# Two projection steps per attention step, moving blocks of 384 and 384 columns for 512 and 256, three projection accumulators with one value bank, and reordered first loads and last down projection

### What is the reference?

```python
def trunk(x, mem, ...):
    for l in range(DEPTH):                       # DEPTH = 2
        x = x + token_mixer(rms_norm(x, g_mix[l]), ...)
        x = x + cross_attention(rms_norm(x, g_cross[l]), mem, ...)
        x = x + conv_ffn(rms_norm(x, g_ffn[l]), ...)
    return rms_norm(x, g_final)

def token_mixer(h, w_in, sink, g_oa, g_ob, w_out, cos, sin):
    qa, ka, va, qb, kb, vb = jnp.split(h @ w_in, cuts, axis=-1)
    oa = rms_norm(banded_attention(qa, ka, va, ...), g_oa)       # 8 heads of 64, window 128
    ob = rms_norm(dilated_mixture(qb, kb, vb), g_ob)             # 8 heads of 64, three dilations
    return jnp.concatenate([oa, ob], axis=-1) @ w_out

def cross_attention(h, mem, g_mem, w_cq, w_ckv, w_co):           # 4 heads of 128, 256 memory rows
    ...
def conv_ffn(h, w_gu, conv_w, conv_b, w_down):                   # D_FF = 2816
    g, u = jnp.split(h @ w_gu, 2, axis=-1)
    gc = gp[:, :-2] * conv_w[0] + gp[:, 1:-1] * conv_w[1] + gp[:, 2:] * conv_w[2] + conv_b
    return (gelu(gc) * u) @ w_down
```

### Which lines change?

- The second stage of the dilated heads (B1) takes two `outa` items in each attention step, ahead of its value products; B0 takes five projection items in each. Before, these were spread by count over the steps, together with the transposes, squares and loads as entries of their own.
- `outa` uses PSUM banks 0, 1, 2 (row tile modulo 3) where it used banks 1 and 2; the value products of B1 use bank 5 for every group where they alternated between 0 and 5.
- The 768 moving columns of the FFN's gate and up, and of the cross queries, are cut 384 and 384 where they were cut 512 and 256. The readers' views follow.
- At the start, the first weight tile is issued first on one queue, and the first halves of the input are shared by two queues. At the end, the last down chunk finishes its row tiles at different times, the last norm is worked out for two row tiles ahead of the other four, and each store takes two row tiles.

The hunks for the cross queries, for `outa` on TensorE and for the add on VectorE, which only carry the same bank and column numbers, are left out.

```diff
@@ -204,23 +206,31 @@
 
-def turned_beside(last):
-
-    out = []
-    for i, step in enumerate(last):
-        out.append(step)
-        k, part = divmod(i - 4, 5)
-        if 0 <= k < KD // 2 and part in (0, 2):
-            out.append([turn_items("out", k)[part // 2]])
-    return out + [[("unspill", 0)]]
-
-
-def beside_last_stage():
-
-    late = [[("memload", b, TURNED) for b in range(3)]]
-    late += [[item] for k in (KD // 2, KD // 2 + 1) for item in turn_items("out", k)]
-    late += [[("scale", "mem", b)] for b in range(3)] + [[("square", "ob0", t)] for t in range(NT)]
-    return weave_steps(first_half_out(), late)
+def beside_first_dilated(third, oa):
+
+    out = [third[5 * i:5 * i + 5] for i in range(len(third) // 5)]
+    for i, item in enumerate(oa):
+        out[i].append(item)
+    for k, step in zip(range(KD // 2), out[-KD // 2:]):
+        for part, item in enumerate(turn_items("out", k)):
+            step.insert(3 + 2 * part, [item])
+    out[-1] += third[len(third) // 5 * 5:] + [[("unspill", 0)]]
+    return [flat(step) for step in out]
+
+
+def beside_second_dilated():
+
+    dense = first_half_out()
+    out = [dense[i] + dense[i + 1] for i in range(0, len(dense), 2)]
+    out[2] = [("memload", b, TURNED) for b in range(3)] + out[2]
+    turn = turn_items("out", KD // 2) + turn_items("out", KD // 2 + 1)
+    for i, item in enumerate(turn):
+        out[3 + i].insert(1, item)
+    for b in range(3):
+        out[7 + b].append(("scale", "mem", b))
+    for t in range(NT):
+        out[5 + t].append(("square", "ob0", t))
+    return out
 
@@ -276,6 +275,16 @@
         out += step[len(before):]
+    return out
+
+
+def beside_each(steps, sides):
+
+
+    out = []
+    for i, step in enumerate(steps):
+        before = [x for x in step if x[0] != "value"]
+        out += before + (sides[i] if i < len(sides) else []) + step[len(before):]
     return out
@@ -328,9 +337,8 @@
     oa = [[("square", "oa", t)] for t in range(NT)] + [[("rstd", "oa", part)] for part in range(4)]
-    side = spread(oa, third[SOONER:2 * 3 * KD], 3) + turned_beside(third[2 * 3 * KD:])
-    items += weave(steps[a:b], side)
-    items += weave(steps[b:], beside_last_stage())
+    items += beside_each(steps[a:b], beside_first_dilated(third[SOONER:], oa))
+    items += beside_each(steps[b:], beside_second_dilated())
 
@@ -387,8 +395,6 @@
 
-    if stage == "B1" and g % 2 == 0:
-        return 0
     return 2 if stage == "X" and g % 2 == 1 else O_BANK
@@ -419,7 +425,7 @@
     if kind == "outa" and it[3] == 0:
-        return [(1 + t % 2, ("keep", t) if it[1] else ("add", kind, it[1], t)) for t in (2 * it[2], 2 * it[2] + 1)]
+        return [(t % 3, ("keep", t) if it[1] else ("add", kind, it[1], t)) for t in (2 * it[2], 2 * it[2] + 1)]
     if (kind, it[2:3]) in (("out", (KD // 2,)), ("co", (HX // 2,))):
@@ -700,13 +705,17 @@
 
+        def halves(row):
+
+            return row.rearrange("p (a n) -> p a n", a=2)
+
         def split_views(what, n):
...
             if what == "qx":
-                at = q_banks(n)[0] * 512
-                return [region("X", "q")[s][:, n, :] for s in range(2)], ps_flat[:, at:at + TOK]
+                first = q_banks(n)[0]
+                return ([halves(region("X", "q")[s][:, n, :]) for s in range(2)], PS[:, first:first + 2, 0:HALF])
             c, i = n // 2, n % 2
@@ -721,19 +730,20 @@
 
+        def rows_of(t):
+
+            return out[t * P:(t + 2) * P, :].rearrange("(a p) n -> p a n", a=2)
+
         block = ctx.enter_context(nc.Block())
...
         def _(sp):
-            sp.dma_start(EYE[:, :], eye).then_inc(const_landed, 16)
-            sp.dma_start(GC[:, :], gain_cols).then_inc(const_landed, 16)
-            for c in range(2):
-                for t in range(NT):
-                    half = slice(512 * c, 512 * c + 512)
-                    sp.dma_start(X[:, t, half], x_in[t * P:(t + 1) * P, half]).then_inc(x_landed[t][c], 16)
-                if c == 0:
-                    sp.dma_start(W_IN[:, 0, :], weights[0]).then_inc(w_landed[0], 16)
+            sp.dma_start(W_IN[:, 0, :], weights[0]).then_inc(w_landed[0], 16)
+            for t in range(1, NT, 2):
+                sp.dma_start(X[:, t, 0:512], x_in[t * P:(t + 1) * P, 0:512]).then_inc(x_landed[t][0], 16)
+            for t in range(NT):
+                sp.dma_start(X[:, t, 512:D], x_in[t * P:(t + 1) * P, 512:D]).then_inc(x_landed[t][1], 16)
             sp.dma_start(W_IN[:, 1, :], weights[1]).then_inc(w_landed[1], 16)
@@ -745,10 +755,10 @@
                         .then_inc(w_landed[s], 16)
-            for t in range(NT):
-                sp.wait_ge(scaled, DEPTH * total["scale"] + t + 1)
-                sp.dma_start(out[t * P:(t + 1) * P, 512:D], X[:, t, 512:D]).then_inc(out_landed[0], 16)
-            sp.wait_ge(out_landed[0], 16 * NT)
+            for t in range(0, NT, 2):
+                sp.wait_ge(scaled, DEPTH * total["scale"] + t + 2)
+                sp.dma_start(rows_of(t)[:, :, 512:D], X[:, t:t + 2, 512:D]).then_inc(out_landed[0], 16)
+            sp.wait_ge(out_landed[0], 16 * NT // 2)
 
@@ -994,9 +1003,8 @@
                         pe.wait_ge(lo_done, at(l, ("t", "ffn", k, 1)))
-                    ins = weights_first([PS[:, 2 * u, :], PS[:, 2 * u + 1, 0:DEC_SEQ]],
-                                        [[xt[s][:, k, 0:SEQ] for s in range(2)],
-                                         [xt[s][:, k, SEQ:TOK] for s in range(2)]],
+                    ins = weights_first([PS[:, 2 * u + i, 0:HALF] for i in range(2)],
+                                        [[xt[s][:, k, h0:h0 + HALF] for s in range(2)] for h0 in (0, HALF)],
                                         u, slice(k * P, (k + 1) * P), k == 0, k == KD - 1)
@@ -1098,6 +1105,28 @@
                                     ins.then_inc(down_ready, 1)
+
+            def last_down_chunk(l, chunk, first_tile, g_first):
+
+                def part(j, t):
+                    for k in (2 * j, 2 * j + 1):
+                        ins = acts_first(PS[:, t, :], [hid[s][:, k * TOK + t * P:k * TOK + (t + 1) * P]
+                                                       for s in range(2)],
+                                         (j + 1) % 2, slice((k % 2) * 512, (k % 2) * 512 + 512), k == 0, k == 5)
+                    return ins
+
+                begin_tile(first_tile)
+                for t in range(NT):
+                    pe.wait_ge(down_added, DOWN0 - NT + chunk * NT + t + 1)
+                    part(0, t)
+                begin_tile(first_tile + 1)
+                for t in range(NT // 2):
+                    part(1, t)
+                begin_tile(first_tile + 2)
+                for t in range(NT):
+                    part(2, t).then_inc(down_ready, 1)
+                    if t + NT // 2 < NT:
+                        part(1, t + NT // 2)
 
@@ -1123,8 +1152,11 @@
                         hidden_block(l, 16, 2 * i + b, b)
-                for c in range(2):
-                    down_chunk(l, l * 6 + 4 + c, l * TPL + PRE + 60 + 3 * c, 16, 6, c, c)
+                down_chunk(l, l * 6 + 4, l * TPL + PRE + 60, 16, 6, 0, 0)
+                if l < DEPTH - 1:
+                    down_chunk(l, l * 6 + 5, l * TPL + PRE + 63, 16, 6, 1, 1)
+                else:
+                    last_down_chunk(l, l * 6 + 5, l * TPL + PRE + 63, 16)
 
@@ -1140,6 +1172,11 @@
                 act.wait_ge(act_step, l * total_steps + steps[0])
+
+            act.dma_start(EYE[:, :], eye).then_inc(const_landed, 16)
+            act.dma_start(GC[:, :], gain_cols).then_inc(const_landed, 16)
+            for t in range(0, NT, 2):
+                act.dma_start(X[:, t, 0:512], x_in[t * P:(t + 1) * P, 0:512]).then_inc(x_landed[t][0], 16)
 
@@ -1269,7 +1306,7 @@
                         act.wait_ge(oa_ready, l + 1)
-                    nc.scalar.activation(part[:, t, :], PS[:, 1 + t % 2, :], ACT.Copy,
+                    nc.scalar.activation(part[:, t, :], PS[:, t % 3, :], ACT.Copy,
                                          scale=RS[:, OA + t:OA + t + 1]).then_inc(kept, 1)
@@ -1304,14 +1341,15 @@
                     own(DEPTH, residual_square(t, c))
-            act.wait_ge(rs_ready, 2 * DEPTH + 1)
             act.wait_ge(halves_made, NT)
             for t in range(NT):
+                act.wait_ge(rs_ready, 2 * DEPTH + (1 if t < EARLIER else 2))
                 nc.scalar.activation(X[:, t, 0:512], X[:, t, 0:512], ACT.Copy,
                                      scale=RS[:, t:t + 1]).then_inc(halves_scaled, 1)
-                act.wait_ge(halves_scaled, t + 1)
-                act.dma_start(out[t * P:(t + 1) * P, 0:512], X[:, t, 0:512]).then_inc(out_landed[1], 16)
-            act.wait_ge(out_landed[1], 16 * NT)
+                if t % 2:
+                    act.wait_ge(halves_scaled, t + 1)
+                    act.dma_start(rows_of(t - 1)[:, :, 0:512], X[:, t - 1:t + 1, 0:512]).then_inc(out_landed[1], 16)
+            act.wait_ge(out_landed[1], 16 * NT // 2)
 
@@ -1532,14 +1570,14 @@
 
```

(63 more changed lines are left out.)

### What does the profiler show before the change?

How to read it: one execution, slowest core, us unless ns; L and a number is a source line. 1 busy time by engine, 2 the same in 40 slices (tenths; PEclk the granted TensorE clock), 3 DMA queues, 4 the chain that set the end, 5 groups by cost and what they waited for, 6 DMA issues and landing times. The chain is left out here.

```text
span 2274.7 us, 36512 instructions
## 1 busy us (share of the span) xinstructions
PE 2183.2 (96%) x13528; PEld 1918.2 (84%) x13528; DVE 1093.7 (48%) x2157; ACT 631.7 (28%) x1562; POOL 937.3 (41%) x1090
## 2 busy tenths in 40 slices
PE   7999989999999999999999999899999999999997
PEld 7989977987888888888898988779878888888885
DVE  3575654436544145235356665454364532451352
ACT  3455453234311011001044555433342100110012
POOL 3312203442355455555442122125334554555554
PEclk9999999999999999999999999899999999999999
DMA  6200022220111222212241101122111221222212
GB/s 216 72 20 29 29 75 74 66 75 29 55 58 64 65 65 61 68 56 65 65 149 38 29 29 45 66 67 77 54 38 57 65 65 58 63 65 65 65 58 90
DMA packets 41988, 144.86 MB, mean 64 GB/s; under 512 B 4880, under 2 KB 5136, under 8 KB 41616
## 3 DMA queue, kind: packets, MB, share of 16 engines
q1 hardware_dynamic: 34560, 119.02, 16.7%
q10 hardware_dynamic: 7312, 24.21, 3.0%
HBM read 133.78 MB, written 9.44 MB: 63 GB/s over the span
## 5 line engine op out<-in xcount | busy, mean ns | idle before, releaser
L761 POOL CAST w_hi<-w_landed_tile 128x1024 fp32r<-128x1024 f32 x216 | 226.4, 1048 | 1300.0 <-PE ps L811 1287.9
L765 POOL TENSOR_TENSOR w_lo<-w_landed_tile,w_hi 128x256 fp32r<-128x256 f32 x864 | 703.1, 843 | 17.3
L811 PE MATMUL ps<-x_turned,w_hi 128*128 128x512 f32 (+1 forms) x3072 | 666.8, 339 | 3.7 <-DVE regions L1483 1.9
L811 PEld LDWEIGHTS ps<-x_turned,w_hi 128*128 128x128 f32 x3072 | 523.1, 188 | 106.5 <-issue 5.5
L811 PE MATMUL ps<-w_hi,x_turned 128*128 128x256 f32 (+1 forms) x2304 | 551.1, 321 | 23.9 <-ACT rows L1272 9.8
L811 PEld LDWEIGHTS ps<-w_hi,x_turned 128*128 128x128 f32 x2304 | 390.7, 192 | 51.4 <-issue 12.3
L811 PE MATMUL ps<-x_turned,w_lo 128*128 128x512 f32 (+1 forms) x1536 | 394.4, 338 | 0.0
L811 PE MATMUL ps<-w_hi,regions 128*128 128x512 f32 (+1 forms) x1312 | 374.7, 369 | 0.0
L811 PE MATMUL ps<-w_lo,x_turned 128*128 128x256 f32 (+1 forms) x1152 | 359.8, 312 | 0.0
L811 PEld LDWEIGHTS ps<-w_hi,regions 128*128 128x128 f32 x1312 | 238.7, 188 | 41.9 <-issue 0.7
L1287 ACT ACTIVATE scratch<-scratch 128x768 f32<-128x768 f32 x44 | 37.3, 848 | 839.0 <-DVE scratch L1553 839.0
(11 more groups left out here) (93 smaller groups left out, 2051.2 us busy)
## 6 DMA issues: line engine op xcount, KB each, us to landing
w_landed_tile<-weights_dram SPq DMA_DIRECT2D x216, 512.0 KB, 3.5
x_hbm<-x_residual ACTq DMA_DIRECT2D x2, 3072.0 KB, 14.0
x_residual<-x_hbm ACTq DMA_DIRECT2D x4, 1536.0 KB, 8.1
rows<-mem_in_dram ACTq DMA_DIRECT2D x8, 512.0 KB, 4.3
scratch<-mem_in_dram ACTq DMA_DIRECT2D x8, 512.0 KB, 5.4
x_residual<-x_in_dram SPq DMA_DIRECT2D x12, 256.0 KB, 6.0
gain<-gains_dram ACTq DMA_DIRECT2D x3, 512.0 KB, 15.4
out<-x_residual ACTq DMA_DIRECT2D x6, 256.0 KB, 3.7
```

Of the source, the lines that this page charges most:

```text
L761: nc.gpsimd.tensor_copy(W_HI[:, s, :], W_IN[:, s, :]).then_inc(w_rounded, 1)
L765: ins = nc.gpsimd.tensor_tensor(W_LO[:, s, c], W_IN[:, s, c], W_HI[:, s, c].bitcast(F32), ALU.subtract)
L811: ins = pe.matmul(dst, lhsT, rhs, start=start, stop=stop, skip_group_check=True)
```

### What were the times without the change?

| what | value |
|---|---|
| time, median of 3 runs | 2272.28 us (2270.22 to 2276.08) |
| the profiled execution's own time | 2276.52 us |
| its span | 2274.7 us |
| PE busy | 2183.2 us, 96% of the span |
| PEld busy | 1918.2 us, 84% |
| DVE / ACT / POOL busy | 1093.7 / 631.7 / 937.3 us |
| mean granted clock of TensorE | 0.991 |
| first transpose on PE; first projection matmul on PE | 8.33 us; 14.98 us |
| first weight tile: DMA issued; GpSimd's cast of it starts; its low part is done | 4.51 us; 11.03 us; 14.93 us |
| last matmul ends; last sum-of-squares read ends; first scaling by rstd starts | 2259.24; 2261.16; 2263.92 us |
| PE busy in 265 to 385 us (layer 0, B0 and B1) | 106.86 of 120 us, clock 0.91 in three of its six stretches of 20 us, otherwise 1.00 |
| PE busy in 1440 to 1500 us (layer 1, B1) | 51.65 of 60 us, clock 0.79, 0.76 and 0.94 |
| PE waits for DVE x_residual L1496 (the adds of `outa`) | 4.9 us, 4 times |

### Faster or slower?

The kernel now needs 1.8% less time.

The kernel after takes 2230.56 us (median, 2229.25 to 2235.67 in 4 runs) against 2273.94 us before in the same session: a ratio of 0.982, 95% interval 0.9802 to 0.9838, 43 us less. The profiled execution has a span of 2227.5 us (2274.7 before), PE busy 2157.5 us, a mean granted clock of 0.997 (0.991 before).

What follows compares the result with a forecast made beforehand. The prediction took TensorE, busy 96% of the span, as the bound. Columns 10, middle 6, start 2 and end 2.5 us summed to 20.5 us, giving 2252, shaded to 2253 us, between 2238 and 2267.

Steps and rivals of the forecast that it cites:

- Middle: B1's output projection: of 14.7 us of waits for kept sums and adds, 8 us come back; net 6 us.
- bad case: Couples gain nothing; value bank and probabilities' transposes wait each B1 step, clock 0.8 longer: about 2281 us; slower given 0.05.
- The third bank "besides": Output projection in B1: a third bank, besides the next step's work, helps the reader finish; part of the 8 us.
- The single value bank, "under 2 us": B1's value products: one bank, with two items (2.7 us of matmuls) before its next use, should cost under 2 us.
- Columns, 10 us: FFN and cross queries: 768 couples of six matmuls each save 0.013 us with 384 columns, 10 us.
- Start, 2 us: Kernel start: the first weight tile, issued first, no longer ends last; the transposes then do, at about 13 us: 2 us.
- end, 2.5 us: Kernel end: four tiles and fewer issues remain behind the last norm, saving 2.5 us.

### Why the forecast had the direction right and the size wrong

The forecast was 2253 us (2238 to 2267), 19 us less; measured were 2230.56 us, 43 us less. The main cause of the outcome is the order beside the second half of the dilated heads (B1). There TensorE makes the sums of the output projection two row tiles at a time, over four items. With two items in each attention step such a pair of sums ends at a step's end, so its reading is over before TensorE asks for a bank again. With that order alone the kernel took 2243.2 us, ratio 0.9867, 30 of the 43 us. Moved by a single item, with the load per step as even, it took 2283.6 us.

- **Middle: right mechanism, mis-sized; this is the step that failed.** The forecast took 8 of 14.7 us of waits (9.8 for kept sums, 4.9 for adds) to come back, without saying why not the rest, less 2 for the value bank: 6 us net. The order alone brought 30. All of the waits came back, and more: PE's idle time in B1 was 9.5 us a layer, 19.0 us in all, of which 2.1 us a layer were waits for transposed probabilities, and it is zero after.
- **The clock was left out of the sum; this is the other half of the miss.** It stood in the profile before, with B1 of layer 1 at 0.79 and 0.76 in two stretches, and the forecast used it only for its bad case. In B1, 74.3 us at 0.95 and 80.6 us at 0.87 lose 3.7 + 10.5 = 14 us of full-speed work. The busy time says nearly the same: with the order alone PE is busy 19.0 us less in the two B1, of which 3.4 us are work moved behind them, so 15.5 us are the same work done faster. Idle and slow work together are 34.5 us. The spans of the two profiled executions differ by 32.5 us (2274.7 and 2242.2), the medians by 30. The timeline shows the waits ahead of the slow matmuls: after a wait of 2.50 us a 512-column matmul took 0.43 us, a few us later 0.23 us. That the waits bring the clock down is borne out by both directions: it is 1.00 in B1 in the kernels without them, and 0.71 in the 22 us around and behind a wait of 3.8 us that the shift by one item put in. The two levels are what the Trainium skill gives in "TensorE: Matmul & The Clock Gate", section "What's actually happening", in the table of the two states: 1.2 and 2.4 GHz. The trace agrees by the ratio of the two paces.
- **The third bank "besides": worth nothing.** With the banks alone the kernel took 2274.3 us, ratio 1.0006, and four waits for kept sums of up to 2.3 us stayed: the second tile of a pair still needs a bank that the pair before used. In the new order both banks are free anyway. The wait is made by ScalarE's order: the reading of the sums comes behind two exponentials (0.74 and 0.73 us) and a square, and began 1.7 us after the pair's last product had ended (329.31 to 330.97 us). The Trainium skill, "TensorE: Matmul & The Clock Gate", section "Architectural detail: the array is 16× 32×32, not 1× 128×128", says that ScalarE's queue is strictly first in, first out; the trace agrees, with the reading begun only after all three.
- **The single value bank, "under 2 us": right within what was measured.** The kernel after with the two old banks took 2228.4 us; the waits for value halves are 2.5 us with one bank and 0.5 us with two. The difference of the medians, 2 us, is inside the intervals.
- **Columns, 10 us: right in size, the reason open.** The kernel after with 512 and 256 columns took 2238.8 us, 8 us more; six matmuls on one weight block fell from 1.053 to 1.040 us. The forecast set a measured 1.053 us against a computed one (columns at full clock and 0.013 us for each matmul). The same working gives the old cut 3 x (0.213 + 0.107) + 6 x 0.013 = 1.04 us too, so it does not say why mixed sizes took longer. That the number came true is in part luck.
- **Start, 2 us, and end, 2.5 us: right in kind, both smaller.** Neither was run alone; this is read from the two traces. The first projection matmul starts at 13.70 us for 14.98. The first weight tile is split by 9.5 us for 14.93, but the first transpose starts at 9.77 us for 8.33; that the input's first tiles now share the queues' time with the weight tile is the likely reason, and was not tested. From the last matmul's end to the end of the span it takes 14.1 us for 15.5. (The forecast read one scaled tile per 1.15 us; its rows give 1.17.) That is 2.6 us together for 4.5, and from the last gate block to the end only 0.8 us are saved, since the last matmul comes 0.6 us later behind that block.

With 30 for the order, 8 for the columns and 2.6 for the two ends, 41 of the 43 us have a place. The five projection items in each step of the first half of the dilated heads (B0) were never run alone: the stretch up to the first kept sum is 2.5 us shorter in layer 0, 1.3 of it at the start, and 0.1 us in layer 1.

### What carries over to other kernels?

When matmuls that fill a bank are woven between another loop's steps, place the end of each accumulation at the end of a step, so that the reader, which stands in its engine's order behind that step's own work, is done before the next accumulation starts; spreading items evenly by count leaves this to chance. Another bank does not help where each group takes two banks, one of them still a bank of the group before, and the reader is late by more than one tile's work (here 1.7 us for 0.68 us). Count everything that stands ahead of the reader in its engine's order, DMA issues too: three of them made a wait of 2.4 us one of 3.8 us here. When such a wait is found in the profile, look at the granted clock behind it and add that loss to the wait before sizing the gain.

### What did the runs show of the hardware that was not expected?

- In the kernel before, idle time cost nearly as much again behind it: 19 us of it, in waits of up to 2.5 us, went with some 14 us lost at the lower clock, and the two layers of one execution, with the same items in the same order and the same waits (4.9, 2.4 and 2.1 us in each), lost different amounts (0.95 over 74 us, 0.87 over 81 us). After the waits were gone both layers took 58.5 us.
- The length of a wait did not say what followed it. In the order shifted by one item, a wait of 2.57 us was followed by 4.5 us at a granted clock of 0.62 (340.50 to 345 us), and one of 2.55 us by 9.8 us at 1.00 (1468.23 to 1478 us). In the kernel before, matmuls behind a wait of 0.72 us in B0 ran slow as well (at 270.42 us; granted clock 0.83 in 270 to 280 us). What decides was not found out.
- Times scatter more where such waits are: 2267.5 to 2279.0 us in 15 runs of the kernel before, 2281.9 to 2290.3 us in 5 runs of the shifted order, but 2242.0 to 2245.4 us in 4 runs with the new order alone. That the clock is the cause of the scatter was not tested.
- Six matmuls of 384 columns take 1.040 us, three of 512 mixed with three of 256 take 1.053 us, for the same 2304 columns. In unmixed stretches three of 256 take 0.36 us and three of 512 take 0.68 us (2212.10 to 2212.78 us at the end of the kernel after), 1.04 us together; why mixing the sizes costs 0.013 us was not tested.
